# First pass of a hybrid decoder kernel: four heads of tile 0 apart, and gathers of u and v rows in turn from pick 8

## The diff under test

Four heads of tile 0 instead of two are taken apart, so that query tiles 0 to 7 are computed for tile 0 first and, after the last normalised rows of tile 1 are transposed, for tile 1. Heads 4 to 7 go on as tiles of 256 columns. The places of the scores among the pick steps are 0 for heads 0 to 3 and 13, 18, 24, 29 for the rest, and the window of head 1's list ends at step 8. On GpSimd the gathers v 0 to 7 no longer go out together ahead of u 8; from pick 8 on each u gather is followed by the v gather eight picks back. From pick 16 on the order of the gathers is as it was.

```diff
--- before.py
+++ after.py
@@ -133,16 +133,19 @@
 
 
 FIRST_TAIL = [("o", 0, 4), ("o", 1, 5), ("xo", 0, 0), ("o", 2, 2), ("o", 3, 3), ("sk", 0, 4), ("sk", 1, 0), ("n", 2, 0, 2),
-              ("pq", 0, 4), ("pq", 1, 5), ("sc", 0, 0), ("xo", 1, 6), ("pq", 2, 2), ("pq", 3, 3), ("sc", 1, 4), ("n", 2, 1, 0),
-              ("qb", 0, 2), ("qb", 1, 3), ("qb", 2, 4), ("qb", 3, 5), ("pq", 4, 0), ("pq", 5, 1), ("sb", 0, 2), ("sb", 1, 3)]
+              ("pq", 0, 4), ("pq", 1, 5), ("sc", 0, 0), ("xo", 1, 6), ("pq", 2, 2), ("pq", 3, 3), ("pq", 4, 4), ("sc", 1, 5),
+              ("pq", 5, 0), ("pq", 6, 1), ("sc", 2, 2), ("pq", 7, 3), ("sc", 3, 4), ("n", 2, 1, 0),
+              ("qb", 0, 2), ("qb", 1, 3), ("qb", 2, 5), ("qb", 3, 4), ("sb", 0, 0), ("sb", 1, 1),
+              ("qb", 4, 2), ("qb", 5, 3), ("qb", 6, 5), ("qb", 7, 4), ("sb", 2, 0), ("sb", 3, 1)]
+APART_HEADS = 4
 FIRST_BANKS = {(0, *at[:-1]): at[-1] for at in FIRST_TAIL}
 
 
 def first_tail():
 
     jobs = [(at[:-1], "dve" if at[0] == "xo" else "act", 2 if at[0] in ("xo", "sk", "n") else 1, 1) for at in FIRST_TAIL]
-    for h in range(2, PH):
-        jobs += [(("pq", c), "act", 1, 1) for c in queries_before(h)] + [(("sc", h), "act", 2, 1)]
+    for h in range(APART_HEADS, PH):
+        jobs += [(("pq", c), "act", 1, 1) for c in queries_of(0, h)] + [(("sc", h), "act", 2, 1)]
     return jobs
 
 
@@ -247,13 +250,18 @@
     return tuple(range(2 if h == 1 else 2 * h + 2, min(2 * h + 4, 2 * PH)))
 
 
+def queries_of(p, h):
+
+    return ((2 * h, 2 * h + 1) if not p and h == APART_HEADS else ()) + queries_before(h)
+
+
 def places(p):
 
     mine = phase_jobs(p)
     late = [k for k, j in enumerate(mine) if j[0] == ("pq", 0)][0]
     early = [k for k, j in enumerate(mine) if j[0] == ("c", 0)][0]
     if p == 0:
-        score = {("sc", h): (0, 0, 5, 11, 15, 19, 24, 29)[h] for h in range(PH)}
+        score = {("sc", h): (0, 0, 0, 0, 13, 18, 24, 29)[h] for h in range(PH)}
         at, out = 0, []
         for j in mine:
             at = score.get(j[0], at)
@@ -382,10 +390,10 @@
         for n in range(2):
             add(p, "xo", n, "xo", nt - 1)
         for a in range(PH // 2):
-            if p or a:
+            if p or a >= APART_HEADS // 2:
                 add_block(p, "pq", a)
             else:
-                add(p, "pq", a, "qb", BLK - 1)
+                add(p, "pq", a, "qb", BLK * a + BLK - 1)
     return units, last
 
 
@@ -770,6 +778,8 @@
         def head_window(p, k):
 
             ends = [AHEAD[p, "sc", h + n - 1] for h, n in head_groups(p)] + [FIRST if p == 0 else step_base(p) + CARRY if carries(p) else step_base(p) - OVER]
+            if p == 0:
+                ends[2] = NU
             return ends[k], ends[k + 1]
 
         def turns_to(p, i, h=PH - 1):
@@ -989,17 +999,15 @@
                 gather(tables[1], vrow, v % NV, v).then_inc(v_in[v % NV], 16)
 
             for m in range(STEPS_IN_ALL):
-                if m == NU:
+                if m == LAG:
                     pool.wait_ge(job_done, JOB[0, "xo", 1] + 1)
-                    for v in range(NV):
-                        gather_values(v)
                 if m < len(picks):
                     if m == 0 or turn_of_pick(m) > turn_of_pick(m - 1):
                         pool.wait_ge(idx_done, turn_of_pick(m))
                     if m >= NU:
                         pool.wait_ge(u_read, m - NU + 1)
                     gather(tables[0], urow, m % NU, m).then_inc(u_in[m % NU], 16)
-                if m >= LAG + NV:
+                if m >= LAG:
                     gather_values(m - LAG)
 
 
@@ -1139,10 +1147,11 @@
             def ask_tile(name, i, c):
 
                 begin(name)
-                if c == 0 and not i:
-                    await_unit((0, "pq", 0))
+                u = (0, "pq", c // BLK)
+                if c % BLK == 0 and not i:
+                    await_unit(u)
                 for k in range(KC):
-                    m = pe.matmul(ps[:, BANK[name], 0:P], slot((0, "pq", 0))[:, k, c * P:c * P + P], hT[:, k, i * P:(i + 1) * P],
+                    m = pe.matmul(ps[:, BANK[name], 0:P], slot(u)[:, k, c % BLK * P:c % BLK * P + P], hT[:, k, i * P:(i + 1) * P],
                                   start=(k == 0), stop=(k == KC - 1))
                 end(m)
 
@@ -1151,7 +1160,7 @@
                 begin(name)
                 await_evac(pe, (0, "qb" if i else "pq", 2 * h + 1))
                 for j in range(2):
-                    m = pe.matmul(ps[:, BANK[name], j * P:(j + 1) * P], qp[h][:, j, i * P:(i + 1) * P], skT[:, 2 * h + j, :],
+                    m = pe.matmul(ps[:, BANK[name], j * P:(j + 1) * P], qp[h % 3][:, j, i * P:(i + 1) * P], skT[:, 2 * h + j, :],
                                   start=True, stop=True)
                 end(m)
 
@@ -1180,16 +1189,20 @@
                 for b in (6, 7):
                     holder[b] = (0, "xo", 1)
                 end(last)
-                for c in range(2, BLK):
+                for c in (2, 3, 4):
                     ask_tile((0, "pq", c), 0, c)
                 score_tile((0, "sc", 1), 0, 1)
+                for c in (5, 6):
+                    ask_tile((0, "pq", c), 0, c)
+                score_tile((0, "sc", 2), 0, 2)
+                ask_tile((0, "pq", 7), 0, 7)
+                score_tile((0, "sc", 3), 0, 3)
                 norm_transposes(2, 1)
-                for c in range(BLK):
-                    ask_tile((0, "qb", c), 1, c)
-                for c in range(BLK, BLK + 2):
-                    project((0, "pq", c), c, hT)
-                for h in range(2):
-                    score_tile((0, "sb", h), 1, h)
+                for a in range(APART_HEADS // 2):
+                    for c in range(BLK * a, BLK * a + BLK):
+                        ask_tile((0, "qb", c), 1, c)
+                    for h in range(2 * a, 2 * a + 2):
+                        score_tile((0, "sb", h), 1, h)
 
             def trunk(p):
                 l, g = layer_of(p), p % 2
@@ -1380,8 +1393,8 @@
                     norm_transposes(2, nt - 1)
                 else:
                     first_tail(norm_transposes)
-                for h in range(0 if p else 2, PH):
-                    for c in queries_before(h):
+                for h in range(0 if p else APART_HEADS, PH):
+                    for c in queries_of(p, h):
                         project((p, "pq", c), c, hT)
                     begin((p, "sc", h))
                     await_evac(pe, (p, "pq", 2 * h + 1))
@@ -1650,7 +1663,7 @@
 
                     def queries(kind, i, some):
                         for c in some:
-                            evac((0, kind, c), qp[c // 2][:, c % 2, i * P:(i + 1) * P], ps[:, BANK[0, kind, c], 0:P])
+                            evac((0, kind, c), qp[c // 2 % 3][:, c % 2, i * P:(i + 1) * P], ps[:, BANK[0, kind, c], 0:P])
 
                     def scores(kind, i, h):
                         evac((0, kind, h), S[i][:, h * 256:(h + 1) * 256], ps[:, BANK[0, kind, h], 0:2 * P])
@@ -1665,15 +1678,19 @@
                     queries("pq", 0, range(2))
                     scores("sc", 0, 0)
                     squares(2, 1)
-                    queries("pq", 0, range(2, BLK))
+                    queries("pq", 0, (2, 3, 4))
                     scores("sc", 0, 1)
                     group_exps(0, 0)
+                    queries("pq", 0, (5, 6))
+                    scores("sc", 0, 2)
+                    queries("pq", 0, (7,))
+                    scores("sc", 0, 3)
                     evac((0, "n", 2, 1), hT[:, :, P:2 * P], chunks(pt((0, "n", 2, 1))))
-                    queries("qb", 1, range(BLK))
-                    for c in range(BLK, BLK + 2):
-                        evac((0, "pq", c), qp[c // 2][:, c % 2, 0:n], pf((0, "pq", c)))
-                    for h in range(2):
-                        scores("sb", 1, h)
+                    for a in range(APART_HEADS // 2):
+                        queries("qb", 1, range(BLK * a, BLK * a + BLK))
+                        for h in range(2 * a, 2 * a + 2):
+                            scores("sb", 1, h)
+                    group_exps(0, 1)
 
                 exps(0, P, (p, "s", 0))
                 exps(1, P, (p, "s", 1))
```

## The computation

```python
def _peer(h, w_pq, sub_keys, peer_u, peer_v):
    ...
    q = jnp.einsum('td,de->te', t, w_pq).reshape(T, PEER_HEADS, 2, PEER_HALF)
    s = jnp.einsum('thpk,hpnk->thpn', q, sub_keys.astype(q.dtype)).astype(jnp.float32)
    s1, i1 = lax.top_k(s[:, :, 0], PEER_TOPK)
    s2, i2 = lax.top_k(s[:, :, 1], PEER_TOPK)
    cand = (s1[..., :, None] + s2[..., None, :]).reshape(T, PEER_HEADS, PEER_TOPK * PEER_TOPK)
    cidx = (i1[..., :, None] * N_KEYS + i2[..., None, :]).reshape(T, PEER_HEADS, PEER_TOPK * PEER_TOPK)
    top_s, pos = lax.top_k(cand, PEER_TOPK)
    idx = jnp.take_along_axis(cidx, pos, axis=-1).reshape(T, PEER_HEADS * PEER_TOPK)
    g = jax.nn.softmax(top_s, axis=-1).reshape(T, PEER_HEADS * PEER_TOPK).astype(t.dtype)
    ...
        ue = jnp.take(peer_u, ib, axis=0).astype(tb.dtype)
        a = jax.nn.gelu(jnp.einsum('td,ted->te', tb, ue))
        ve = jnp.take(peer_v, ib, axis=0).astype(tb.dtype)
        return jnp.einsum('te,ted->td', gb * a, ve)
```

## Baseline

| | before |
|---|---|
| time, median of 3 runs | 4257.37 us (4244.85 to 4260.84) |
| the profiled execution's own time | 4246.81 us |
| its span | 4245.0 us |
| TensorE / VectorE / GpSimd / ScalarE busy | 78% / 69% / 62% / 24% |
| moved by DMA | 1522.37 MB, mean 359 GB/s |
| of it by the gathers (software queue) | 1208.11 MB in 2304 gathers |

### Profiler output for the unedited kernel

One profiled execution on the slowest core, in us unless ns is written; L12 is line 12 of the kernel. 1 busy time (PEld: TensorE's weight loads), 2 busy tenths in 40 slices (PEclk: granted clock), 3 DMA queues, 4 the chain that ended last, 5 costly groups with the idle time before them and its releaser, 6 DMA issues. The chain is left out here.

```text
span 4245.0 us, 37106 instructions
## 1 busy us (share of the span) xinstructions
PE 3331.4 (78%) x11224; PEld 1974.6 (47%) x11224; DVE 2925.4 (69%) x5930; ACT 1012.2 (24%) x2939; POOL 2637.4 (62%) x2318
## 2 busy tenths in 40 slices
PE   9999989998688688885678679887689667655555
PEld 6866636665454235663354246654445322222211
DVE  2110688987678778877786789987778676576653
ACT  1002321122223221122124420122323121212123
POOL 0000575675566677787777686777667766666665
PEclk9999999999899898887888789898789889888867
DMA  5344899999999999999999999999999999999998
GB/s 216 139 159 168 303 351 375 370 403 406 392 363 383 361 366 393 404 403 408 409 405 405 373 342 403 405 404 353 405 405 392 367 364 368 366 367 370 369 377 333
DMA packets 462383, 1522.37 MB, mean 359 GB/s; under 512 B 41221, under 2 KB 45605, under 8 KB 462185
## 3 DMA queue, kind: packets, MB, share of 16 engines
q0 software_dynamic: 331776, 1208.11, 73.5%
q1 hardware_dynamic: 130408, 311.90, 19.5%
HBM read 1512.62 MB, written 7.23 MB: 358 GB/s over the span
## 5 line engine op out<-in xcount | busy, mean ns | idle before, releaser
L981 POOL DMA_INDIRECT urow<-in_peer_u_dram,idx x1152 | 1340.0, 1163 | 1071.0 <-DVE idx L1913 440.0
L981 POOL DMA_INDIRECT vrow<-in_peer_v_dram,idx x1152 | 1295.2, 1124 | 522.3 <-issue 330.8
L1049 PE MATMUL ps<-vrow,diag 128*128 128x512 f32 (+1 forms) x2068 | 1019.8, 715 | 454.9 <-DMA vrow<-in_peer_v_dram,idx 250.6
L1076 PE MATMUL ps<-RH,W 128*128 128x256 f32 (+1 forms) x4544 | 1184.7, 422 | 133.5 <-DMA W<-in_w_in_dram 49.5
L1076 PEld LDWEIGHTS ps<-RH,W 128*128 128x128 f32 x4544 | 895.6, 198 | 428.5 <-issue 133.8
L1781 DVE CUSTOM_DVE_ANT_0 urow<-urow,T 128x1024 f32<-128x1024 f32 x712 | 869.7, 1225 | 203.8 <-DMA urow<-in_peer_u_dram,idx 118.8
L1049 PEld LDWEIGHTS ps<-vrow,diag 128*128 128x128 f32 (+1 forms) x2068 | 354.1, 204 | 1069.2 <-issue 944.1
L1797 DVE SCALAR_TENSOR_TENSOR X<-vrow,wts,X 128x1024 f32<-128x1024 f32 x590 | 759.8, 1288 | 109.3 <-issue 94.7
L1781 DVE CUSTOM_DVE_ANT_0 urow<-urow,ps 128x1024 f32<-128x1024 f32 x376 | 451.3, 1220 | 241.4 <-DMA urow<-in_peer_u_dram,idx 192.7
L1480 ACT ACTIVATE gel<-dots 128x4 f32<-128x4 f32 x288 | 58.8, 204 | 1728.0 <-DVE dots L1781 1260.3
L1498 ACT ACTIVATE diag<-ident,wts 128x128 f32<-128x128 f32 (+1 forms) x645 | 223.5, 372 | 288.1 <-remote 133.8
(11 more groups left out here) (271 smaller groups left out, 2325.3 us busy)
## 6 DMA issues: line engine op xcount, KB each, us to landing
W<-in_w_in_dram SPq DMA_DIRECT2D x56, 2048.0 KB
W<-in_w_pq_dram SPq DMA_DIRECT2D x16, 2048.0 KB
urow<-in_peer_u_dram,idx POOLq DMA_INDIRECT x1152
vrow<-in_peer_v_dram,idx POOLq DMA_INDIRECT x1152
W<-in_w_a_out_dram SPq DMA_DIRECT2D x8, 2048.0 KB
W<-in_w_b_out_dram SPq DMA_DIRECT2D x8, 2048.0 KB
W<-in_w_mix_o_dram SPq DMA_DIRECT2D x8, 2048.0 KB
W<-in_w_xq_dram SPq DMA_DIRECT2D x8, 2048.0 KB
```

Source lines behind the costliest of these rows:

```text
L981: return pool.indirect_dma_start(ring[:, slot, :], None, table, bass.IndirectOffsetOnAxis(ap=idx[:, q % TSLOT, e:e + 1], axis=0))
L1049: o = pe.matmul(out, diag[:, pe_turn[m] % NDIAG, 0:rows], vrow[:, m % NV, b * 512:(b + 1) * 512], start=m in pe_first, stop=m in pe_last)
L1076: m = pe.matmul(pf(name), slot(u)[:, k, c % BLK * P:c % BLK * P + P], src[:, k, 0:ncols(name[0] % 2)], start=(k == 0), stop=(k == KC - 1))
```

## A guess before measuring

The DMA engines, 0.99 busy from 1400 us on, were taken as the bound; up to 5 us of early idle DMA time won, mostly given back, made a net of -5 to +6 us: 4254 us, range 4238 to 4270.

## Timing with the edit

New time over old: 1.003, so close to no change.

| | before | after |
|---|---|---|
| time, median of 38 runs each | 4248.52 us (4237.55 to 4275.03) | 4263.05 us (4243.69 to 4278.66) |
| ratio after to before | | 1.003, 95% interval 1.002 to 1.0039 |
| the profiled execution's own time | 4246.81 us | 4266.99 us |
| its span | 4245.0 us | 4264.0 us |
| 73rd gather issued | 568.47 us | 578.98 us |

The change makes the kernel slower, by 14.5 us in the medians. Gathers are counted in the timeline of GpSimd; the 73rd is a u gather in both orders, 10.5 us late after the change, and the 601st is 10.1 us late.

The account below looks back on a forecast made before the run.

Parts of the forecast that it names:

- a net of -5 to +6 us: Whole kernel: early gain of up to 5 us of idle DMA time, mostly given back by the later first sum.
- What the change removes is the 7.41 us wait for head 1's list: GpSimd ahead of u 16: this 7.41 us wait goes; the 6.32 us wait of v 8 for the first sum stays.
- lose about as much: DMA engines shortly after the first gather: stretches beside 480 to 500 us each lose about the same 2.8 us.
- Block 2 is requested about 8 us later, near 458 us: Query weights on TensorE: four more narrow tiles, 7.41 us, come first, so block 0 is spent and block 2 requested later.
- The first sum comes near 489 us: TensorE: four wide query tiles instead of two stand ahead of the first sum, 481.51 us in the kernel before.
- Both kernels stand at the same pick near 542 us: End of TensorE's first pass: 16 sums by the last score in both; next sums wait for second-pass parameters, 541.59 us before.
- The way to slower that was named: Block 2 lands about 20 us after its request, sums start near 493 us, 12 us late, none made up: 4269 us.
- within 0.5%: Whole kernel's time against the kernel before: chance 0.91; faster by over 0.5% 0.05, slower by over 0.5% 0.04.
- lost time to be kept: From 1400 us to the end the DMA engines are 0.99 busy, so time lost there early is not made up.

Follow-up runs that it names:

- The heads alone: The changed kernel with the old order of the gathers, v 0 to 7 together ahead of u 8: 4270.55 us, ratio 1.0016 to the kernel before.
- a late end alone: The kernel before with query tiles 13, 14 and 15 computed twice, late in TensorE's first pass: 4249.87 against 4245.02 us, ratio 1.0009.

## Looking back

### Why the prediction was wrong

The prediction was 4254 us and no change; the kernel became 0.3% slower (4263.05 against 4248.52 us over 38 runs each). The time lies in the range given, 16 us to either side, which is wider than the loss itself; the sum behind it does not hold. That sum was a net of -5 to +6 us, and the measured net is +14.5 us.

**The main cause.** Taking four heads apart puts more query work ahead of the first sum on TensorE (the matmuls that add a gathered v row to the result), and lengthens TensorE's wait for a block of query weights there from 4.44 to 7.87 us. The first sum so moves from 481.5 to 501.2 us. Until it is done no v buffer is free, GpSimd waits 27.0 us ahead of the ninth v gather instead of 6.3, and the DMA engines are 44% busy from 480 to 500 us instead of 86%. With both parts of the change kept and only the places of the first sums moved forward, so that they fill the wait for the weights, the first sum came at 472.9 us, the share was 1.03, and the kernel took 0.999 of the time of the kernel before on the same chip (interval 0.9976 to 1.0004), on another chip 0.9987 (0.9969 to 1.0006). On the first of these chips the same kernel with the first sums at a later place, from 492.4 us on, was 10.3 us slower (2.6 to 20.7, an estimate by resampling); on the other the change as it is was 7.2 us slower, with overlapping intervals. The new order of the gathers alone took 1.0002 (0.9986 to 1.0018), which ends below the change's 1.002 to 1.0039: it is not the cause. The heads alone took 1.0016 (1.0 to 1.0031).

**"What the change removes is the 7.41 us wait for head 1's list": right, and worth nothing.** The wait is gone, but the next gather of v waits for the first sum in any case. With the new order of the gathers alone that gather went out at 483.6 us, against 484.3. The idle DMA time that could be won was also smaller than said: the stretches beside the 2.8 us lost from 480 to 500 us do not "lose about as much", with shares of 1.03 before it and 0.91 (1.8 us) behind it.

**"Block 2 is requested about 8 us later, near 458 us": the step that failed first.** Only the four narrow query tiles that now come ahead (7.41 us) were counted: 458 us is 8 us after the end of tile 1's own four in the kernel before, 449.7 us. This block of query weights, which the wide tiles wait for, was requested at 463.95 us, 12.5 us later than the 451.45 of the kernel before. Left out were two more scores (about 1.3 us), a wait of 3.61 us for ScalarE, which had to empty each head's queries before the score, and a lower clock behind it: from 440 to 460 us the granted clock is 0.74 where it was 1.00, so part of that time ran at the lower of the two levels, 1.2 of 2.4 GHz, after TensorE had stood idle, and 64 matmul instructions took 9.61 us where the next 64 took 7.31. The Trainium skill, "TensorE: Matmul & The Clock Gate", Part 1, states that the clock is gated down when the array has not been busy. The rows agree, 2.3 us for this one group. The size varies by execution: in a second trace of the same kernel the wait was 2.11 us, the group took 7.41 us, and the request came at 460.04 us, near the forecast.

**"The first sum comes near 489 us": 12 us short.** The wide tiles started 11.4 us later (481.17 against 469.76 us), and two more of them added 8.0 us (16.54 against 8.53); together 19.4 of the 19.7 us. The block took 17.2 us from its request to its first matmul, against 18.3 before; 489 us left it about 16 (489 less 14.1 for four wide tiles, 1 for the score and the 458 of the request), or under 14 with the wait for ScalarE right ahead of the first sum, 2.33 us before and 2.62 after, which the forecast left out. With the earlier request of the second trace the first sum still came at 495.3 us, 6 us past the forecast. The Trainium skill, "DMA: Bandwidth & Descriptors", section "Queues, rings and completion order", states that each DMA engine takes turns between the queues it has work for. The trace does not contradict that: with the DMA share at 0.98 from 460 to 480 us the block did not come at once, and VectorE waited until 482.64 us, past the block's first matmul, for a u gather to land.

**"Both kernels stand at the same pick near 542 us": wrong in the trace.** The count was right: 16 sums precede the last score of this pass in both. But the last score came at 544.4 instead of 534.2 us (540.1 in the second trace), since the sums and queries are one queue on TensorE, and the longer waits on it (7.87 us for the block, 3.61 us for ScalarE) were not charged to that queue. The 73rd gather, the first row compared behind this place, was 10.5 us late.

**The way to slower that was named** (the block lands as late after its request as before, first sum near 493 us, 4269 us) was the one that happened, with a later request and two slowed tiles on top. Its price of 12 us was near the 14.5 us measured. It had no chance of its own: 4269 us is 0.3% over the 4257 us of the page before, and so falls in the class "within 0.5%", which was given 91 in 100.

**What stays open.** The traces and the times do not agree on how the loss reaches the end. In the traces the lag of the 73rd gather (how much later it goes out than in the kernel before) follows the end of TensorE's first pass, taken at the transpose of the second pass's parameters: +10.5 us with that end 9.7 us late, +8.2 with it 7.7 us late by work added at the end alone, -0.9 where the first sum was held back to 493.3 us but that end left in place. The times follow the first sum more: held back in the kernel before, which also made GpSimd wait 15 us for VectorE's dots, 1.0023 (1.0007 to 1.004); late with the order of the queries turned so that TensorE ended on time, 1.0018 (1.0004 to 1.0032); a late end alone, 1.0009 (0.9994 to 1.0024). Those intervals overlap, so the shares of the two are not settled, nor where after the 73rd gather the cost of a late first sum alone comes in: the one trace with the order turned has no lag left at the 601st gather (-1.2 us). The size also varies: on another chip the change took 1.0006 of the time before (0.9993 to 1.0019), with the first sum at 495.3 us.

### What to carry to other kernels

When work is moved ahead of the first consumer of a ring of buffers, count the whole queue of the engine that frees the first buffer: its waits for evacuations, the later release of a weight slot and so the later load, and the clock after an idle stretch, not only the instructions moved. A wait removed ahead of an in-order queue shows up at the next one behind it, so follow the queue to the first wait that stays. If a wait for a load can't be avoided, place work that is ready, here the sums that free the buffers, in it.

### What the runs showed that was not expected

A later wait of up to 10 us comes and goes between executions. VectorE's masking of the second pass's small gating matrix waits for something for which the trace names no engine of this core, 5.5 to 10.2 us in five of the eleven traces: in one of the two of the changed kernel, and in one of the two with the first sums moved forward. With the new order of the gathers alone, VectorE's waits between 560 and 640 us, longest first, begin so (us in total, times, longest):

```profile
DVE KV L2098 <- remote: 10.2, 1, 10.2
```

and in the changed kernel, second trace:

```profile
DVE KV L2117 <- remote: 9.9, 1, 9.9
```

The first traces of the kernel before and of the change show 0.2 and 0.8 us there, for TensorE. In the four traces in which the wait is 9.1 us or more, the lag of the gathers behind those of the kernel before grows by 9.7 to 11.9 us between the 97th and the 101st gather, in the others by at most 1.8. With the gathers alone it goes from -0.3 to 11.2 us, while that kernel's time is that of the kernel before. One trace's span is therefore worth little for a change of 0.3%. What the wait is for is open.

In the first trace of the change the lag then stays at 11.2 to 11.3 us from the 145th to the 235th gather, 715 to 876 us. The prediction expected lost time to be kept because the DMA engines are full, and named that from 1400 us on. In this earlier stretch VectorE has no time to spare either: it is busy for 98.68 of the 100 us from 700 to 800 us, beside a DMA share of 1.00. Only from 820 to 840 us do the two part, with VectorE busy for 19.52 of 20 us at a DMA share of 0.83; there it is VectorE that leaves no room. Which of them keeps the lag in the rest is not shown.
